# Mixture-of-experts kernel: experts ranked on partitions by two small products, three loads and the first gather moved into the routing stage

**Profile.** One profiled execution on the slowest core, in us unless ns is written; L12 is line 12 of the kernel. 1 busy time (PEld: TensorE's weight loads), 2 busy tenths in 40 slices (PEclk: granted clock), 3 DMA queues, 4 the chain that ended last, 5 costly groups with the idle time before them and its releaser, 6 DMA issues. The chain is left out here.

```text
span 2670.2 us, 37163 instructions
## 1 busy us (share of the span) xinstructions
PE 2147.3 (80%) x14731; PEld 1424.5 (53%) x14731; DVE 782.0 (29%) x1935; ACT 525.4 (20%) x1205; POOL 14.6 (1%) x14
## 2 busy tenths in 40 slices
PE   4967997797799788779979877776799979776675
PEld 2745544565554557767764434443576854443443
DVE  2653121537412124631132311112442143121112
ACT  1132111324211112211221110111342221111102
POOL 0000000000000000000000000000000000000000
PEclk8978998897899898889989978888899989988888
DMA  9944999751799993003229999998522149999994
GB/s 341 350 190 180 385 426 426 267 211 37 298 381 427 425 337 128 1 17 126 95 101 416 427 429 429 429 428 365 180 95 100 59 184 424 428 428 428 429 428 198
DMA packets 128934, 764.64 MB, mean 286 GB/s; under 512 B 17312, under 2 KB 21664, under 8 KB 90912
## 3 DMA queue, kind: packets, MB, share of 16 engines
q1 hardware_dynamic: 128800, 762.77, 70.5%
HBM read 761.70 MB, written 1.05 MB: 286 GB/s over the span
## 5 line engine op out<-in xcount | busy, mean ns | idle before, releaser
L1876 PE MATMUL PS<-ring,scratch 128*32 128x256 f32 x4352 | 345.1, 486 | 223.9 <-DMA ring<-in_moe_w_up 103.8
L1876 PEld LDWEIGHTS PS<-ring,scratch 128*32 128x32 f32 x4352 | 185.5, 139 | 395.1 <-issue 311.3
L1847 PE MATMUL PS<-ring,scratch 128*64 128x512 f32 x1152 | 270.5, 601 | 22.6 <-DMA ring<-in_moe_w_up 8.8
L332 PE MATMUL PS<-scratch,ring 128*128 128x256 f32 (+1 forms) x960 | 210.5, 389 | 27.5 <-PEq L138 27.5
L2233 DVE TENSOR_TENSOR act_rows<-scratch,PS 128x256 f32<-128x256 f32 x34 | 20.4, 601 | 655.9 <-PE PS L1876 655.9
L332 PEld LDWEIGHTS PS<-scratch,ring 128*128 128x128 f32 (+1 forms) x960 | 179.1, 192 | 56.8 <-issue 29.8
L1847 PEld LDWEIGHTS PS<-ring,scratch 128*64 128x64 f32 x1152 | 90.2, 138 | 192.7 <-issue 186.0
L332 PE MATMUL PS<-X,ring 128*128 128x256 f32 x608 | 137.3, 389 | 16.8 <-PEq L138 6.9
L332 PE MATMUL PS<-H,ring 128*128 128x256 f32 x512 | 117.8, 391 | 26.3 <-PEq L138 26.3
L332 PEld LDWEIGHTS PS<-X,ring 128*128 128x128 f32 x608 | 118.6, 196 | 36.2 <-issue 8.3
L1889 PE MATMUL PS<-ring,scratch 128*32 128x512 f32 x1088 | 129.9, 620 | 9.6 <-DMA ring<-in_moe_w_down 8.5
(11 more groups left out here) (467 smaller groups left out, 2538.9 us busy)
## 6 DMA issues: line engine op xcount, KB each, us to landing
ring<-in_moe_w_down SPq DMA_DIRECT2D x88, 2048.0 KB, 19.0
ring<-in_moe_w_gate SPq DMA_DIRECT2D x64, 2048.0 KB, 18.9
ring<-in_moe_w_gu SPq DMA_DIRECT2D x62, 2048.0 KB, 18.0
ring<-in_moe_w_up SPq DMA_DIRECT2D x62, 2048.0 KB, 19.0
ring<-in_w_ada SPq DMA_DIRECT2D x24, 2048.0 KB, 13.4
scratch<-in_moe_w_down SPq DMA_DIRECT2D x9, 2048.0 KB, 11.7
ring<-in_xa_wkv SPq DMA_DIRECT2D x8, 2048.0 KB, 8.1
ring<-in_a_w_in SPq DMA_DIRECT2D x6, 2048.0 KB, 12.0
```

The source lines that it names most:

```text
L332: last = nc.tensor.matmul(C.PS[m * x:m * x + m, i % nb, 0:N], w, rhs, start=(k == 0), stop=(k == len(pairs) - 1))
L1847: last = nc.tensor.matmul(C.PS[64 * i:64 * i + 64, bank, :], x[:, k, 64 * i:64 * i + 64], w[:, j, col], start=(k == 0), stop=(k == n - 1))
L1876: last = nc.tensor.matmul(C.PS[32 * g:32 * g + 32, bank, 0:S], M.xg[:, k, 32 * i:32 * i + 32], w[:, j, at + S * h:at + S * h + S], start=( ...
```

**Old kernel.**

- time, median of 3 runs: 2667.69 us (2662.16 to 2672.8)
- profiled execution: its own time, its span: 2672.02 us, 2670.2 us
- mean granted clock: 0.895
- PE busy; DVE; ACT: 2147.3 us (80%); 782.0 us (29%); 525.4 us (20%)
- HBM read: 761.70 MB, mean 286 GB/s
- slices of the span in which the DMA engines are busy 9 tenths or more: 21 of 40
- first product of `route`, first and last of the four stages: 233.9 us, 2166.6 us
- order in place (the cast of line 1766), the same stages: 249.3 us, 2186.0 us

**Computes.**

```python
def _grouped_moe(h, w_router, router_bias, w_gu, w_down):      # layers 1 and 2, 16 experts
    scores = jax.nn.sigmoid(xt @ w_router)
    biased = (scores + router_bias).reshape(n_tok, N_GROUPS, EXPERTS_PER_GROUP)
    g_sel = jnp.argmax(jnp.sum(lax.top_k(biased, 2)[0], axis=-1), axis=-1)
    _, local_idx = lax.top_k(biased[g_sel], TOP_K)             # two experts of the best group
    gate_w = scores[expert_idx]; gate_w = gate_w / jnp.sum(gate_w, axis=-1, keepdims=True)
    gu = xblk @ w_gu[e]                                        # for the tokens of each expert e
    y  = (jax.nn.silu(gu[:, :512]) * gu[:, 512:]) @ w_down[e]
    # out = sum over a token's two experts of gate_w * y

def hier_moe(x, w_group, b_group, w_expert, b_expert, w_gate, w_up, w_down):   # layers 3 and 4, 32 experts
    # group by argmax of a softmax, two experts of it by top_k, gate = softmax(top_v) * p_grp
    h = jax.nn.silu(xb @ w_gate[e]) * (xb @ w_up[e]);  y = h @ w_down[e]
```

**Modification.**

`route` now also ranks the experts. With one expert on each of E partitions, a product of ones with the choices gives every expert's count along the row, another gives its own count down the partitions, and each has the expert's number over 64 subtracted by a product with a constant table; VectorE compares and sums them to a rank, marks the place of that rank, and one product with the experts' numbers turns the marks into the order in one row. ScalarE writes it as integers, and SyncE issues the first three loads of pair 1 still in `route`. The same stage builds the pick tables of pair 0 in two operations on all experts' first places, gathers pair 0's tokens and copies them out. Ahead of the choice six products of 256 columns with no use of their result are added; some VectorE operations are merged, unlinked or moved ahead of the logits. In `experts` the loop of loads starts at pair 0's remaining three, and ScalarE loads its Silu table at the start.

```diff
+WARM, EARLY = 6, RING - 3
+
+
+def route(C, tag, M, X, hier, ahead, sources):
...
-    b = C.B[8]
     br = router.bias(C)
-    lt = b[:, 1456:1456 + P]
+    lt = C.B[8][:, 1456:1456 + P]
+    b = C.B[9]
...
+    n, u0 = E - FIXED, C.used
+    table = lambda at, w: C.B[9][0:E, at:at + w]
+    falls = C.B[9][:, 32:64]
+    place, more, hits, rank_of, number = table(64, n), table(96, E), table(128, n), table(160, 1), table(161, 1)
...
             for i in ahead:
                 C.load_spare(sp, i)
+            sp.wait_ge(ordered, 1)
+            es = [sp.value_load(M.order[0:1, x:x + 1], min_val=0, max_val=E - 1) for x in range(2)]
+            for j in range(EARLY):
+                v = u0 + 3 + j
+                sp.wait_ge(C.slot_free[v % RING], v // RING)
+                sp.dma_start(C.unit(v), sources[j // 2](es[j % 2])).then_inc(C.slot_loaded[v % RING], 16)
...
+            for k in range(WARM):
+                nc.tensor.matmul(C.PS[:, 2, 0:S], C.ones[:, :], X[:, k, :], start=True, stop=True)
             pe.wait_ge(chosen, 1)
             nc.tensor.matmul(C.PS[:, 2, 0:E], lt, sel[:, 0, :], start=True, stop=True)
             nc.tensor.matmul(C.PS[:, 2, 64:64 + E], lt, sel[:, 1, :], start=True, stop=False)
-            nc.tensor.matmul(C.PS[:, 2, 64:64 + E], C.ones[:, :], sel[:, 0, :], start=False, stop=True)
+            nc.tensor.matmul(C.PS[:, 2, 64:64 + E], C.ones[:, :], sel[:, 0, :], start=False, stop=True).then_inc(ranks, 1)
             for tt in range(TT):
-                last = nc.tensor.matmul(C.PS[:, 3, 0:E], C.ones[:, :], sel[:, tt, :], start=(tt == 0), stop=(tt == 1))
-            last.then_inc(ranks, 1)
+                nc.tensor.matmul(C.PS[:, 3, 0:E], C.ones[:, :], sel[:, tt, :], start=(tt == 0), stop=(tt == 1))
+            for tt in range(TT):
+                nc.tensor.matmul(C.PS[0:E, 3, 64:64 + E], C.ones[:, 0:E], sel[:, tt, :], start=(tt == 0), stop=False)
+            nc.tensor.matmul(C.PS[0:E, 3, 64:64 + E], falls[:, 0:E], lt[:, 0:E], start=False, stop=True)
+            for tt in range(TT):
+                nc.tensor.matmul(C.PS[0:E, 3, 128:129], sel[:, tt, :], C.ones[:, 0:1], start=(tt == 0), stop=False)
+            nc.tensor.matmul(C.PS[0:E, 3, 128:129], lt[:, 0:E], falls[:, 0:1], start=False, stop=True).then_inc(ranks, 1)
+            pe.wait_ge(tokens, TT)
+            pe.wait_ge(picked, 1)
+            for k in range(KT):
+                if k == 2:
+                    pe.wait_ge(ranked, 1)
+                    nc.tensor.matmul(C.PS[0:1, 2, 256:256 + n], number, hits, start=True, stop=True)
+                    nc.tensor.matmul(C.PS[0:1, 2, 320:320 + E], rank_of, C.ident[0:E, 0:E], start=True, stop=True).then_inc(placed, 1)
+                for tt in range(TT):
+                    last = nc.tensor.matmul(C.PS[:, k // 4, (k % 4) * P:(k % 4 + 1) * P], M.htok[:, tt, k * P:(k + 1) * P],
+                                            M.pick[:, tt, :], start=(tt == 0), stop=(tt == 1))
+                if k % 4 == 3:
+                    last.then_inc(gathered, 1)
+            pe.wait_ge(weighed, 1)
+            for tt in range(TT):
+                last = nc.tensor.transpose(C.PS[:, 3, tt * P:(tt + 1) * P], M.pick_w[:, tt, :], C.ident[:, :])
+            last.then_inc(gathered, 1)
...
+            act.wait_ge(placed, 1)
+            nc.scalar.copy(M.order, C.PS[0:1, 2, 256:256 + n]).then_inc(ordered, 1)
+            for g in range(2):
+                act.wait_ge(gathered, g + 1)
+                nc.scalar.copy(M.xg[:, 4 * g:4 * g + 4, :], C.PS[:, g, :].rearrange("p (k c) -> p k c", c=P))
+            act.wait_ge(gathered, 3)
+            nc.scalar.copy(M.gT_next, C.PS[:, 3, 0:S])
...
+            link(nc.vector.tensor_scalar(iota1, M.iota[:, 0:E], 1001.0, None, ALU.add))
+
+            link(nc.vector.memset(falls, -1.0 / 64))
+            link(nc.vector.memset(falls[0:FIXED], -1000.0))
+            link(nc.vector.memset(falls[0:FIXED - 1], -1.0 / 64))
+
+            link(nc.vector.tensor_copy(place, M.iota[0:E, 0:n]))
+            link(nc.vector.tensor_scalar(place[:, 0:2], M.iota[0:E, 0:2], float(n), None, ALU.add))
+            link(nc.vector.tensor_reduce(number, lt[0:E, 0:E], AX_X, ALU.add))
+            link(nc.vector.tensor_scalar(number, number, -1.0, float(E - 1), ALU.mult, ALU.add))
             dve.wait_ge(sig, 1)
-            link(nc.vector.tensor_scalar(iota1, M.iota[:, 0:E], 1001.0, None, ALU.add))
...
+            by_group = lambda x: x.rearrange("p t (g e) -> p t g e", e=per)
+            each = lambda x: x.unsqueeze(3).to_broadcast([P, TT, G, per])
+            link(nc.vector.tensor_tensor(by_group(mk), by_group(esc), each(ghot), ALU.mult))
+            link(nc.vector.tensor_tensor(by_group(mk), by_group(mk), each(gt), ALU.add))
+            pick_first(nc, link, mk, iota1, h1, tmp, s1, mx, sh)
+            link(nc.vector.scalar_tensor_tensor(mk, h1, 2 * NEG, mk, ALU.mult, ALU.add))
+            pick_first(nc, link, mk, iota1, h2, tmp, s2, mx, sh)
+            link(nc.vector.tensor_tensor(sel, h1, h2, ALU.add))
+            dve.sem_inc(chosen, 1)
+            nc.vector.memset(M.gate[:, :, E:E + 2], 0.0)
+            nc.vector.memset(M.rank[:, :, E:E + 2], -1.0)
             if hier:
-
-                link(nc.vector.tensor_reduce(s3, gsc, AX_X, ALU.max))
                 gin = ghot_in[:, 0:8].rearrange("p (t g) -> p t g", t=TT)
-                link(nc.vector.tensor_tensor(gin, gsc, s3.unsqueeze(2).to_broadcast(gsh), ALU.subtract))
-            pick_first(nc, link, gsc, iota1[:, 0:G], ghot, gt, mx, gsh)
-
...
+            dve.wait_ge(ranks, 1)
+            rank, gate = M.rank[:, :, 0:E], M.gate[:, :, 0:E]
+            link(nc.vector.scalar_tensor_tensor(mk, C.PS[:, 2, 0:128].rearrange("p (t n) -> p t n", t=TT)[:, :, 0:E], 1.0,
+                                                sel, ALU.add, ALU.mult))
+            link(nc.vector.tensor_scalar(rank, mk, -1.0, None, ALU.add))
+            first = lambda x: x[:, :, 0:FIXED].unsqueeze(3).to_broadcast([P, TT, FIXED, CAP])
+            by_expert = lambda x: x.rearrange("p t (x c) -> p t x c", c=CAP)
+            slots = M.iota[:, 0:CAP].unsqueeze(1).unsqueeze(1).to_broadcast([P, TT, FIXED, CAP])
+            link(nc.vector.tensor_tensor(by_expert(M.pick), slots, first(M.rank), ALU.is_equal))
+            dve.sem_inc(picked, 1)
+            dve.wait_ge(ranks, 2)
+
+            link(nc.vector.tensor_copy(rank_of, C.PS[0:E, 3, 128:129]))
+            link(nc.vector.tensor_scalar(more, C.PS[0:E, 3, 64:64 + E], rank_of, None, ALU.is_gt))
+            link(nc.vector.tensor_reduce(rank_of, more, AX_X, ALU.add))
+            link(nc.vector.tensor_scalar(hits, place, rank_of, None, ALU.is_equal))
+            dve.sem_inc(ranked, 1)
+            nc.vector.tensor_copy(M.count, C.PS[0:1, 3, 0:E])
             if hier:
...
+            link(nc.vector.tensor_tensor(by_expert(M.pick_w), by_expert(M.pick), first(M.gate), ALU.mult))
+            dve.sem_inc(weighed, 1)
+            dve.wait_ge(ordered, 1)
+            link(nc.vector.tensor_scalar(M.slots, C.PS[0:1, 2, 320:320 + E], 2 * M.wide - 0.5, float(CAP - NARROW), ALU.is_lt, ALU.mult))
+            link(nc.vector.tensor_scalar(M.slots, M.slots, float(NARROW), None, ALU.add))
...
-def order_experts(C, M, link):
-
-    nc, E = C.nc, M.E
-    n = E - FIXED
-    row = lambda at, w: M.list_row[:, at:at + w]
-    key, rank, order, at, square = row(600, E), row(640, n), row(680, n), row(720, n), row(800, n * n)
-    sq = square.rearrange("o (i j) -> o i j", i=n)
-    inner = lambda x: x.unsqueeze(1).to_broadcast([1, n, n])
-    outer = lambda x: x.unsqueeze(2).to_broadcast([1, n, n])
-    iota = M.iota[0:1, :]
-    nc.vector.memset(M.slots[:, 0:FIXED], float(CAP))
-    link(nc.vector.scalar_tensor_tensor(key, M.count, 64.0, iota[:, 0:E], ALU.mult, ALU.subtract))
-    link(nc.vector.tensor_tensor(sq, inner(key[:, FIXED:E]), outer(key[:, FIXED:E]), ALU.is_gt))
-    link(nc.vector.tensor_reduce(rank, sq, AX_X, ALU.add))
-    link(nc.vector.tensor_scalar(at, rank, n - 2.5, float(-n), ALU.is_gt, ALU.mult))
-    link(nc.vector.scalar_tensor_tensor(at, rank, 2.0, at, ALU.add, ALU.add))
-    link(nc.vector.tensor_tensor(sq, inner(at), outer(iota[:, 0:n]), ALU.is_equal))
-    link(nc.vector.tensor_tensor(sq, sq, inner(iota[:, FIXED:E]), ALU.mult))
-    link(nc.vector.tensor_reduce(order, sq, AX_X, ALU.add))
-    link(nc.vector.tensor_copy(M.order, order))
-    link(nc.vector.tensor_scalar(M.slots[:, FIXED:E], rank, 2 * M.wide - FIXED - 0.5, float(CAP - NARROW), ALU.is_lt, ALU.mult))
...
-            def pair(i):
+            def pair(i, first=0):
                 es = pair_experts(sp, 2 * i, E - 1)
-                for j in range(6):
+                for j in range(first, 6):
                     v = u0 + 3 + j
                     src = sources[j // 2](es[j % 2])
                     sp.wait_ge(C.slot_free[v % RING], i + v // RING)
```

(93 more changed lines are left out.)

**Forecast.** It took TensorE's first-pair start and the weight stream to count, with only TensorE's earlier start lasting: chosen + products + gather + copies + barrier, 4 x 2.7 = 11 us earlier, so 2657 us, between 2647 and 2666.

**After the run.** The kernel now needs 0.84% less time.

The changed kernel took 2644.55 us (median of 5 runs, 2640.18 to 2646.41), the kernel before on the same chips 2666.67 us: a ratio of 0.9916, 95% interval 0.9902 to 0.9931, or 22 us less. The profiled executions have spans of 2642.5 and 2670.2 us; they differ by 27.7 us, more than the medians do, because the profiled execution of before was at the upper end of its runs.

A forecast was written before the change was run, and what follows sets the result against it.

The forecast's parts named there:

- the lead of the three early loads: Start of each expert stage: three loads go early into three free slots; their lead is given back in a gap.
- How much earlier the loads would come: Weight loads: about 7 us earlier in the last stage, 2 to 3 us in the smaller ones.
- the work from the start of the pair to that slot: TensorE's work from 2187.14 to the slot needed at 2217.58 in the last stage: follows without a pause.
- TensorE's earlier start: First pair of each expert stage: starts 1.5 to 4 us earlier, 2.7 as the likeliest.
- The choice: Choosing experts, ahead of the products: about 1.5 us shorter in large stages, 0.5 in small ones.
- the row of products between the choice and the gather: From first product to gather: about 5 us against 5.5 before, estimated from 0.63 us for the first, overlapped.
- The gather: Gathering pair 0's tokens: nearly 3.9 us against 5.60 before, since TensorE hardly pauses ahead of it.
- The barrier behind the gather: Between the gather and the first pair: the barrier now follows the gather, 0.8 us more.

**Why the prediction was too small by half.**

The main cause of the 22 us is that TensorE starts the first pair of experts of each expert stage 4.4 to 5.4 us earlier, 20.4 us in the sum of the four stages, while the weight loads still come soon enough behind it. About half of the gain is the granted clock: with the six added products taken out the kernel took 2657.26 us in place of 2644.55. What is left without them is structure. In that kernel the pairs still start 11.1 us earlier in sum: 4.5 us from a shorter choice and 12.3 from the shorter way from the choice to the gather, less 3.2 for a slower gather and 2.5 for the barrier behind it. No run tests the merged VectorE operations, which are in the choice, by themselves.

Below, small stages are the first two, with 16 experts, and large ones the last two, with 32. The kernel's weight loads go through a ring of six slots, and the slot-bound load is the first one that must wait until TensorE has used up a slot.

- That the lead of the three early loads is given back at the first slot was right. The first load came 10.7 us earlier in the last stage, the slot-bound one 5.3 us, and the stream stood still for 3.6 us. With no load issued in the routing stage the kernel took 2644.03 us. How much earlier the loads would come was put too low, 7 us in the large stages and 2 to 3 in the small, where 10.5 to 10.7 and 5 to 6 were measured, at no cost to the total. The prediction read the work from the start of the pair to that slot as free of pauses; it has one of 1.2 us, the same in both kernels.
- That what stays is TensorE's earlier start was right, with a condition that the prediction didn't name: the ranking must be quick too. With the gather early but the ranking on one partition again, the kernel took 2662.41 us. In the large stages of before there was hardly any room, under 1 us: the first load left 0.3 to 1.1 us after TensorE's start, six loads of 2 MB at the measured 430 GB/s take 29.3 us (an estimate), and the slot came free 30.4 us after that start. In the small stages the loads left 2.4 and 3.1 us ahead of TensorE, and the stream already stood still before the slot (4 to 7 GB/s).
- The choice was expected 1.5 us earlier in the large stages and 0.5 in the small ones. Its first product came 1.25 and 1.55 us earlier in the large stages, 0.71 earlier in the first and 0.38 later in the second, so 3.1 us in sum against 4.
- The step that failed is the row of products between the choice and the gather, put at about 5 us against 5.5 before. It took 1.90 us in the last stage and 1.92 to 2.00 in the others. I priced all eleven products like the first one in the trace of before, 0.63 us and overlapped, which was a full 128-column weight load at a granted clock of 0.50. Six of them have 32 weight columns or 16, and the six took under 0.6 us together. The wide ones started 0.22 us apart in place of 0.43, because the clock was up. With the added products taken out the row took 3.01 us in the last stage: so of the 3.1 us by which the term was wrong there, 1.1 is the clock and 2.0 the price of the narrow products. In the small stages it took 2.03 and 2.09 us without the added products, so there nearly all of it is the price. From four times 0.5 us forecast to 14.6 measured the term alone brings 12.6 us more.
- The gather was put at nearly 3.9 us. It took 4.17 to 4.20 in three stages, with two small products inside it, but 5.75 in the third, where the clock fell in it in spite of the added products. So it saved 5.9 us in sum, not the 8.6 that 3.9 would have given.
- The barrier behind the gather was put at 0.8 us more. It cost 0.6 to 0.7 in three stages and 1.28 in the last, which was 0.6 too once no load was issued there; the sum, 3.2 us, is the one forecast.
- Left out was that the clock also reaches into the first pair. In the two small stages of before, the slot-bound load left 33.7 us after TensorE's start, with a granted clock of 0.57 for eight us within the pair; with the change 30.4 and 32.1, another 3.3 and 1.6 us. In the second of them the first 4 us of the pair still ran at 0.57.

The mechanism was right and one term was mis-sized. The terms add up to the 20.4 us at the start of the pair and, with the 4.9 us within it, to 25 us at the slot-bound loads; the last loads of the stages left 24.5 us earlier in sum, and the medians differ by 22.1.

The Trainium skill says in "TensorE: Matmul & The Clock Gate", section "LDWEIGHTS (loading the stationary operand)", that a weight load's time goes by its columns, not by the depth of the contraction. The trace agrees on the columns, in direction: in the row of the last stage four weight loads of 128 columns took 0.53 us, four of 32 columns 0.20. All of them have a depth of 128, so the second half of the sentence is not shown here.

That it is the clock by which the added products help rests on two readings that agree in the last stage: the granted clock over the row of products is 0.50 without them and 1.00 with them, and the wide products start 0.43 and 0.22 us apart, a factor of two.

**What to carry to other kernels.**

Price a chain of small products by the weight columns of each and by the clock that its place will have, not by the first product of the old chain. A stream through a ring of buffers and the engine that empties it move forward only together: before moving one, read how much room the other has (under 1 us in the large stages here, some us in the small ones), and judge an early issue by the first load that waits for a slot. Idle products ahead of a wait help the work that follows it directly: the same six were worth 11 to 13 us where the gather came right behind, and 3 us in the kernel before, where another pause of 3.5 us lay between and the gather still started at half clock. Look at every stage for them: here one of four gathers slowed down in spite of them.

**What the runs showed of the hardware that was not expected.**

The added products can stand in the way. In the second stage of the changed kernel they took 3.86 us in place of 2.76, at a mean granted clock of 0.69, and ran to 699.99, as this timeline of TensorE shows. TensorE went on to its first product behind the choice without a wait, but 7.99 us after the stage's start, against 6.83 without them, and 6.84 in the kernel with the ranking late, in which they ran at full clock and took 2.76 us.

```profile
691.84 1.01 PE L1659 MATMUL PS<-scratch 128*128 128x16 f32 x4 [1.16 <-PEq L138]
...
696.13 3.86 PE L1668 MATMUL PS<-H,ones 128*128 128x256 f32 x12
699.83 0.29 PE L1670 MATMUL PS<-scratch 128*128 128x16 f32 x2
```

Issuing loads takes SyncE time that a barrier can feel. In the last stage the third early load took 1.27 us to issue, to 2159.32, while ScalarE's last copy ended at 2158.80; with no load in that stage TensorE started the pair 15.10 us after the stage's start in place of 15.78.
